# Second feed-forward layer of a hybrid decoder trunk: gate and up products by Strassen's scheme in seven of eleven pairs

## The chip, the cores and the metric

One core of one Trainium2 chip. Times are device microseconds of one launch. The core has TensorE (PE, with its weight loads PEld), VectorE (DVE), ScalarE (ACT), GpSimd (POOL) and SyncE (SP, which only issues transfers here). Timed runs are told by their median; the trace is of one further execution, the profiled one.

## The reference

Two decoder layers over 1040 tokens (16 learned meta tokens and 1024 of the input) with 1024 channels. The change touches only the feed-forward part of the second layer, the last thing before the final norm and the output; the output drops the 16 meta tokens:

```python
def swiglu_ffn(x, w_gate, w_up, w_down):
    return (jax.nn.silu(x @ w_gate) * (x @ w_up)) @ w_down
...
        hn = rms_norm(h, norm_ffn_pre[i])
        f = swiglu_ffn(hn, ffn_w_gate[i], ffn_w_up[i], ffn_w_down[i])
        h = h + rms_norm(f, norm_ffn_post[i])
    return h[:, N_META:]
```

The hidden width is 2816. Everything is float32.

## The kernel before

All activations are kept with channels on the 128 partitions and tokens along the free dimension, 8 channel tiles of 1040 tokens. A float32 product is made of three fp32r matmuls: each operand is a high part (rounded to fp32r) and a low part (the remainder), and high by high, low activation by high weight, and high activation by low weight are summed in PSUM (`gemm`, L829 to L835).

The feed-forward layer runs over 11 pairs (`PAIRS`), each of two 128-wide tiles of the hidden width. A pair has six slabs of weights of 128 x 1024 values: gate and up of its first tile (slots 0 and 1), of its second tile (slots 2 and 3), and two halves of the down weights (slots 4 and 5). SyncE brings slab after slab through `stage`, two buffers of 512 KB (`load`, L691 to L696). GpSimd splits each into its slot of `w_hi` and `w_lo` (`split`, L745 to L775; two operations a slab), as soon as TensorE's last reader of that slot is done.

TensorE works by three cuts of the tokens (in the second layer 336, 344 and 344 columns, without the meta tokens). In `hidden(i, c, f)` (L950) it makes gate and up of one tile for one cut, 2 x 8 x 3 = 48 matmuls, into banks 0 to 3. In `down(i, c)` (L966) it makes the 8 output tiles for one cut, 6 matmuls each, through the three banks 4 to 6. A pair is six `hidden` and then three `down`.

For every `hidden`, ScalarE takes the silu of the gate bank (L2001), VectorE multiplies it with the up bank (`step_product`, L2784), ScalarE makes the high part (L2005) and VectorE the low part (`step_low`, L2792). For every output tile of `down`, VectorE adds the bank to the accumulator `acc` (`add_down`, L2807), which frees the bank. Each engine executes its own list of instructions in order; semaphores tie the lists together. Pairs 1 to 8 are a counted loop, pairs 9 and 10 are written out, the last one interleaved with the final norm, for which ScalarE loads the residual (`norm_load`) before pair 1.

## Time and profile before

| | us |
|---|---|
| median of 3 runs | 2742.78 (2742.24 to 2745.63) |
| the profiled execution | 2744.15 |
| its span, first to last instruction | 2742.4 |
| mean granted TensorE clock | 0.992 |

The profile gives for every engine the time in which an instruction was executing, and for idle time what released the engine. Matmuls are pipelined, so the duration of one (320 ns) overlaps with its neighbours; what a matmul costs is the distance between starts.

### The profile page before, as it was taken

How to read it: one execution, taken by the hardware profiler on the slowest of the kernel's cores; microseconds unless marked ns; L12 is line 12 of the kernel's file. 1: busy time of each engine (PE TensorE's matmuls, PEld its weight loads, DVE VectorE, ACT ScalarE, POOL GpSimd, SP SyncE). 2: the span in 40 equal slices, each digit the busy share in tenths (PEclk: the TensorE clock that was granted, in tenths of full speed). 3: DMA queues.
4: the chain of work that ended last, by engine and by line, in shares of the span. 5: the costliest groups of instructions: out<-in, count | busy, mean ns of one | idle time of the engine just before them, and what ended most of it. 6: DMA issues, size and time to landing. Idle time of an engine off the chain costs nothing.

```text
span 2742.4 us, 44629 instructions
## 1 busy us (share of the span) xinstructions
PE 2669.3 (97%) x18033; PEld 2549.2 (93%) x18033; DVE 1266.0 (46%) x2119; ACT 626.1 (23%) x1108; POOL 1029.7 (38%) x467
## 2 busy tenths in 40 slices
PE   8999999989999999999999999999999999999998
PEld 7999788866999999999999889899899999999997
DVE  5666666566174444444442456711632222222225
ACT  4231333365252000000000332411520000000002
POOL 5444110035254444444333425052544444444431
PEclk9999999999999999999999999999999999999999
DMA  4236321120231222222223139641331111111112
GB/s 163 93 109 136 97 68 58 45 79 19 81 119 61 76 82 82 82 79 78 80 77 96 52 119 278 220 126 32 108 108 46 46 46 46 46 46 46 46 31 82
DMA packets 142549, 232.25 MB, mean 85 GB/s; under 512 B 34016, under 2 KB 104928, under 8 KB 140256
## 3 DMA queue, kind: packets, MB, share of 16 engines
q1 hardware_dynamic: 53552, 134.98, 16.2%
q10 hardware_dynamic: 88880, 95.59, 11.0%
q8 instruction: 87, 1.43, 0.2%
q14 instruction: 30, 0.25, 0.0%
HBM read 172.78 MB, written 61.96 MB: 86 GB/s over the span
## 4 chain that ended last, share of the span: by engine, by line
PE 87%; DVE 6%; ACT 2%; issue 2%; DMA 1%; POOL 1%; ACTq 0%; DVEq 0%; POOLq 0%
PE psum L833 24%; PE psum L834 24%; PE psum L835 24%; PE psum L922 2%; PE psum L1325 2%; PE psum L1299 1%; DVE area L2312 1%; DVE area L2279 1%; PE psum L1147 1%; DVE x_lo L2324 1%; PE psum L1168 1%; PE psum L1312 1%; PE psum L1417 1%; DVE area L2302 1%; DVE area L2289 1%
## 5 line engine op out<-in xcount | busy, mean ns | idle before, releaser
L833 PE MATMUL psum<-x_hi,w_hi 128*128 128x344 f32 (+2 forms) x3456 | 1125.5, 326 | 0.7 <-issue 0.7
L834 PE MATMUL psum<-x_lo,w_hi 128*128 128x344 f32 (+2 forms) x3456 | 1106.8, 320 | 0.0
L835 PE MATMUL psum<-x_hi,w_lo 128*128 128x344 f32 (+2 forms) x3456 | 1106.2, 320 | 0.0
L772 POOL TENSOR_TENSOR w_hi<-stage,const 128x1024 fp32r<-128x1024 f32 x193 | 483.7, 2506 | 1483.5 <-PE psum L835 1315.7
L833 PEld LDWEIGHTS psum<-x_hi,w_hi 128*128 128x128 f32 x3456 | 651.1, 188 | 11.2 <-issue 4.0
L834 PEld LDWEIGHTS psum<-x_lo,w_hi 128*128 128x128 f32 x3456 | 651.4, 188 | 3.3 <-issue 1.7
L835 PEld LDWEIGHTS psum<-x_hi,w_lo 128*128 128x128 f32 x3456 | 650.5, 188 | 0.0
L775 POOL TENSOR_TENSOR w_lo<-stage,w_hi 128x1024 fp32r<-128x1024 f32 x193 | 486.3, 2520 | 15.1
L2784 DVE TENSOR_TENSOR area<-area,psum 128x344 f32<-128x344 f32 (+2 forms) x132 | 67.6, 512 | 652.8 <-ACT area L2001 652.8
L833 PE MATMUL psum<-act_hi,w_hi 128*128 128x344 f32 (+2 forms) x1056 | 341.9, 324 | 7.6 <-DVE area L2807 6.2
L835 PE MATMUL psum<-act_hi,w_lo 128*128 128x344 f32 (+2 forms) x1056 | 337.0, 319 | 0.0
L834 PE MATMUL psum<-act_lo,w_hi 128*128 128x344 f32 (+2 forms) x1056 | 336.1, 318 | 0.0
L2001 ACT ACTIVATE area<-psum 128x344 f32<-128x344 f32 (+2 forms) x132 | 60.5, 459 | 1198.2 <-PE psum L835 1198.0
L2807 DVE TENSOR_TENSOR area<-area,psum 128x344 f32<-128x344 f32 (+2 forms) x480 | 242.6, 511 | 183.9 <-PE psum L835 181.7
L833 PEld LDWEIGHTS psum<-act_hi,w_hi 128*128 128x128 f32 x1056 | 198.6, 188 | 13.1 <-DVE area L2807 10.4
L834 PEld LDWEIGHTS psum<-act_lo,w_hi 128*128 128x128 f32 x1056 | 200.2, 190 | 0.2 <-issue 0.2
L835 PEld LDWEIGHTS psum<-act_hi,w_lo 128*128 128x128 f32 x1056 | 198.5, 188 | 0.0
L2390 DVE TENSOR_TENSOR area<-area 128x512 f32<-128x512 f32 (+7 forms) x282 | 171.0, 654 | 18.2 <-PE psum L1423 7.5
L2792 DVE TENSOR_TENSOR act_lo<-area,act_hi 128x344 fp32r<-128x344 f32 (+2 forms) x132 | 105.1, 796 | 75.8 <-ACT act_hi L2005 75.8
L922 PE MATMUL psum<-area,const 128*128 128x344 f32 (+2 forms) x248 | 84.7, 493 | 28.3 <-ACT area L1529 10.5
L922 PEld LDWEIGHTS psum<-area,const 128*128 128x128 f32 x248 | 49.7, 206 | 55.3 <-issue 31.2
L2005 ACT ACTIVATE act_hi<-area 128x344 fp32r<-128x344 f32 (+2 forms) x132 | 65.0, 492 | 83.9 <-DVE area L2784 83.9
(236 smaller groups left out, 2235.6 us busy)
## 6 DMA issues: line engine op xcount, KB each, us to landing
stage<-wstream SPq DMA_DIRECT2D x193, 512.0 KB, 3.6
s_set<-area ACTq DMA_DIRECT2D x8, 1600.0 KB, 7.1
proj<-area ACTq DMA_DIRECT2D x20, 520.0 KB, 2.7
area<-proj ACTq DMA_DIRECT2D x36, 256.0 KB, 3.9
resid<-area ACTq DMA_DIRECT2D x6, 1376.0 KB, 6.0
area<-resid ACTq DMA_DIRECT2D x6, 1376.0 KB, 10.4
area<-s SPq DMA_DIRECT2D x8, 1024.0 KB, 6.4
area<-proj ACTq DMA_DIRECT2D x12, 520.0 KB, 4.7
```

What stands on the lines that cost most here:

```text
L772: pool.tensor_tensor(per_block(w_hi[:, slot, :]), src, ones_block, ALU.mult).then_inc(high_split, 1)
L775: pool.tensor_tensor(per_block(w_lo[:, slot, :]), src, per_block(w_hi[:, slot, :]).bitcast(F32), ALU.subtract).then_inc(split_done, 1)
L833: mm(out[:, 0:n], w_hi[:, slot, wk], hi[:, xk, a:a + n], start=first, stop=False)
L834: mm(out[:, 0:n], w_hi[:, slot, wk], lo[:, xk, a:a + n], start=False, stop=False)
L835: return mm(out[:, 0:n], w_lo[:, slot, wk], hi[:, xk, a:a + n], start=False, stop=last)
L922: last = mm(sums[:, 0:n], ones, sq[k // 4][:, k % 4, 0:n], start=(k == 0), stop=(k == planes - 1))
L2001: A(gate[st % 2][:, 0:n], bank[2 * (st % 2)][:, 0:n], ACT.Silu).then_inc(silu_done, 1)
L2005: A(act_hi[:, st % 2, a:a + n], f[st % 2][:, 0:n], ACT.Copy).then_inc(act_high, 1)
L2390: tt = lambda o, a, b, op: ch(V.tensor_tensor(o, a, b, op))
L2784: V.tensor_tensor(f[st % 2][:, 0:n], gate[st % 2][:, 0:n], bank[2 * (st % 2) + 1][:, 0:n], mul).then_inc(act_f32, 1)
L2792: V.tensor_tensor(act_lo[:, st % 2, a:a + n], f[st % 2][:, 0:n], act_hi[:, st % 2, a:a + n].bitcast(F32), sub).then_inc(act_ready, 1)
L2807: last = V.tensor_copy(o, src) if first else V.tensor_tensor(o, o, src, add)
```

## The change

Pairs 0 and 1 of the second feed-forward layer stay as they are. Then come seven pairs as 14 sets (one 128-wide tile of gate and up each), then two pairs as the last two were. In the code after, the order of the layer is pair 0, pair 1, `sw_products`, pair 2, pair 3 (their weights are the last slabs, whatever their number).

In a set, the weights are a 2 x 2 block matrix: rows gate and up, columns the two halves of the channels; a11, a12 of gate, a21, a22 of up, each 128 x 512 values. The activations are a 2 x 2 matrix of channel halves and token halves (512 tokens each). Winograd's form of Strassen's scheme needs 7 products in place of 8, with four sums over weights for each set (GpSimd: a21 + a22, a11 - a21, their combination with a11, and a12 minus that) and four over activations made once (T1 to T4, VectorE: three, two, three and three operations of 128 x 2048 elements).

Each product is 4 channel tiles x 3 matmuls of 512 columns. Products 1, 6, 7 and 4 accumulate one after another in one bank, which ScalarE copies out after 1, 6 and 7; product 2 has a bank of its own, products 5 and 3 share one; each of the three kinds is there twice, by the parity of the set. The copies and VectorE's additions give gate and up of both token halves. Down is made for two sets at once: 16 groups of 6 matmuls of 512 columns through banks 6 and 7.

Weights arrive as half slabs of 256 KB in four raw buffers (the halves of `stage`); two of these places, one of them shared with a sum, also take the down weights, four blocks a pair. ScalarE makes the high parts (`sw_high`) up to five blocks ahead of TensorE, GpSimd the low parts (`sw_low`), in a ring of six blocks in slots 0 to 2. T4's high and low parts lie in slots 4 and 5, T3's high part in slot 3. The order of the blocks:

```diff
+for _s in range(SW_SETS):
+    SW_ORDER += [(1, _s)] if _s == 0 or _s % 2 else []
+    SW_ORDER += [(5, _s), (6, _s), (2, _s), (7, _s)]
+    if _s % 2 == 0 and _s:
+        SW_ORDER += [(0, 4 * (_s // 2 - 1) + d) for d in range(4)]
+    elif _s % 2 and _s + 1 < SW_SETS:
+        SW_ORDER += [(1, _s + 1)]
+    SW_ORDER += [(4, _s), (3, _s)]
+SW_ORDER += [(0, 4 * (SW_PAIRS - 1) + d) for d in range(4)]
```

SyncE's loads of a set:

```diff
+                    for t in range(SW_SETS):
+                        q = t // 2 - 1 if t % 2 == 0 else t // 2
+                        downs = t and (t % 2 == 0 or t + 1 == SW_SETS)
+                        if downs:
+                            sp.wait_ge(*sw_at("ready", SW_BLOCK[5, t] + 1))
+                            sw_load("d1", 4 * q + 1)
+                        if t + 1 < SW_SETS:
+                            sp.wait_ge(*sw_at("sums", 4 * t + 4))
+                            sw_load("a11", t + 1)
+                        sp.wait_ge(*sw_at("ready", SW_BLOCK[7, t] + 1))
+                        if downs:
+                            sw_load("d0", 4 * q)
+                            sw_down_late(q)
+                        if t + 1 < SW_SETS:
+                            if downs:
+                                sp.wait_ge(*sw_at("ready", SW_BLOCK[0, 4 * q + 2] + 1))
+                            sw_load("a21", t + 1)
+                            sp.wait_ge(*sw_at("ready", SW_BLOCK[4, t] + 1))
+                            sw_load("a22", t + 1)
+                            sp.wait_ge(*sw_at("ready", SW_BLOCK[3, t] + 1))
+                            sw_load("a12", t + 1)
```

`sw_down_late` loads the third and fourth down block when the low halves of the first and second are made. GpSimd's list:

```diff
+                for t in range(SW_SETS):
+                    pool.wait_ge(*sw_at("a21", 16 * (t + 1)))
+                    pool.wait_ge(*sw_at("a22", 16 * (t + 1)))
+                    sw_sum(sw_s1sum, a21, a22, ALU.add)
+                    pool.wait_ge(*sw_at("a11", 16 * (t + 1)))
+                    sw_sum(a21, a11, a21, ALU.subtract)
+                    if t == 0 or t % 2:
+                        sw_low(1, t)
+                    pool.wait_ge(*sw_at("sums", 4 * t + 1))
+                    sw_sum(a11, sw_s1sum, a11, ALU.subtract)
+                    sw_low(5, t)
+                    sw_low(6, t)
+                    sw_low(2, t)
+                    pool.wait_ge(*sw_at("sums", 4 * t + 3))
+                    sw_sum(a12, a12, a11, ALU.subtract)
+                    sw_low(7, t)
...
+                    sw_low(4, t)
+                    sw_low(3, t)
```

TensorE's list, where each `sw_product` first waits for its block's low part:

```diff
+                for t in range(SW_SETS):
+                    if t == 0 or t % 2:
+                        sw_p1(t)
...
+                    sw_product(5, t, sw_c(t), lambda k: sw_t12[:, 0, k, :], lambda k: sw_t12[:, 1, k, :], True)
+                    pe.wait_ge(*sw_at("copied", 3 * t + 1))
...
+                    sw_product(6, t, sw_a(t), lambda k: sw_t12[:, 2, k, :], lambda k: sw_t12[:, 3, k, :], False)
...
+                    sw_product(2, t, sw_b(t), *sw_x(1, 0), True)
+                    pe.wait_ge(*sw_at("copied", 3 * t + 2))
...
+                    sw_product(7, t, sw_a(t), lambda k: sw_t3_hi[k // 2][:, k % 2, :], lambda k: sw_t3_lo[:, k, :], False)
+                    if t % 2 == 0 and t:
+                        sw_down(t // 2 - 1)
+                    elif t % 2 and t + 1 < SW_SETS:
+                        sw_p1(t + 1)
+                    pe.wait_ge(*sw_at("copied", 3 * t + 3))
...
+                sw_down(SW_PAIRS - 1)
```

ScalarE's list for a set:

```diff
+                    sw_high(SW_BLOCK[6, t] + 5)
+                    if t % 2 == 0 and t:
+                        sw_act_high(t - 1, 1)
+                    if t:
+                        act.wait_ge(*sw_at("act_low", 2 * t))
+                    sw_copy(sw_s2, 6, t)
+                    sw_high(SW_BLOCK[2, t] + 5)
+                    sw_high(SW_BLOCK[7, t] + 5)
+                    if t:
+                        act.wait_ge(*sw_at("f1", t))
+                    sw_copy(sw_s3, 7, t)
+                    sw_silu(t, 0)
```

VectorE's list in pair 1, where `sw_t1`, `sw_t2`, `sw_t3_sum` and `sw_t4_sum` make the activation sums and the `low` functions their low parts:

```diff
+                    step(1, 0)
+                    sw_t1()
+                    step(1, 1)
+                    sw_t2()
+                    step(1, 2)
+                    sw_t_low(0)
+                    sw_t_low(1)
+                    step(1, 3)
+                    sw_t3_sum()
+                    step(1, 4)
+                    step(1, 5)
+                    sw_t3_low()
+                    sw_t4_sum()
+                    add_down(1, 0)
+                    add_down(1, 1)
+                    add_down(1, 2, tiles=range(0, 4))
+                    sw_t4_low(0)
+                    add_down(1, 2, tiles=range(4, KT))
+                    sw_t4_low(1)
+                    sw_sets()
```

On GpSimd, the splits of pair 2 wait for the last product, and those of slots 1 and 2 for the first half and the whole of the last down. ScalarE's loads of the residual now come after the last product.

## Rows read from the trace of the kernel before

**Rows 1.** The page: busy us (share) xinstructions of each engine.

```profile
PE 2669.3 (97%) x18033; PEld 2549.2 (93%) x18033; DVE 1266.0 (46%) x2119; ACT 626.1 (23%) x1108; POOL 1029.7 (38%) x467
```

**Rows 2.** Window of one pair: length; PE, PEld, DVE, ACT, POOL busy; PEclk, DMA, GB/s.

```profile
2151.55:2219.75 68.20, 67.71 (x434) 67.44 (x433) 19.98 (x36) 5.68 (x12) 29.05 (x13) 1.00 0.15 46
```

**Rows 3.** Chain that ended last, around one down stage: start, us, operation.

```profile
2151.55 0.47 ACT area L2001
...
2154.20 0.50 DVE area L2807
2154.75 0.42 PE psum L833
...
2219.75 0.47 ACT area L2001
```

**Rows 4.** Timeline, TensorE, one hidden group of 48 matmuls, and 352 columns.

```profile
2106.34 0.31 PE L833 MATMUL psum<-x_hi,w_hi 128*128 128x336 f32 x1
...
2113.74 0.32 PE L833 MATMUL psum<-x_hi,w_hi 128*128 128x336 f32 x1
...
1019.84 0.32 PE L833 MATMUL psum<-x_hi,w_hi 128*128 128x352 f32 x1
...
1021.76 0.32 PE L833 MATMUL psum<-x_hi,w_hi 128*128 128x352 f32 x1
```

**Rows 5.** Timeline, weight loads of 512-column float32 matmuls (scores).

```profile
670.74 0.19 PEld L1299 LDWEIGHTS psum<-area 128*128 128x128 f32 x1 [0.24 <-issue]
671.17 0.19 PEld L1299 LDWEIGHTS psum<-area 128*128 128x128 f32 x1 [0.24 <-issue]
```

**Rows 6.** Groups by form: busy us, mean ns, idle before them.

```profile
L2996 DVE TENSOR_TENSOR x_lo<-area,x_hi 128x1024 fp32r<-128x1024 f32 x8 | 9.6, 1224 | 19.9 <-ACT x_hi L2190 19.6 <-DVE area L2390 0.3
...
L2578 DVE TENSOR_TENSOR area<-area 128x512 f32<-128x512 f32 x9 | 6.2, 690 | 0.0
...
L2663 DVE TENSOR_TENSOR x_lo<-dn_result,x_hi 128x2080 fp32r<-128x2080 f32 x2 | 4.7, 2341 | 0.0
...
L1925 ACT ACTIVATE area<-psum 128x512 f32<-128x512 f32 x32 | 18.2, 596 | 10.2 <-PE psum L1312 10.2
...
L2190 ACT ACTIVATE x_hi<-area 128x1024 fp32r<-128x1024 f32 x8 | 8.4, 1057 | 0.6 <-ACT spare_slots L2130 0.5
...
L1759 ACT ACTIVATE area<-area 128x512 f32<-128x512 f32 x9 | 5.7, 631 | 0.3
...
L775 POOL TENSOR_TENSOR w_lo<-stage,w_hi 128x1024 fp32r<-128x1024 f32 x193 | 486.3, 2520 | 15.1
```

**Rows 7.** DMA issues: queue, count, KB each, median us to landing.

```profile
stage<-wstream SPq DMA_DIRECT2D x193, 512.0 KB, 3.6
...
area<-s SPq DMA_DIRECT2D x8, 512.0 KB, 9.4
...
const<-const_in SPq DMA_DIRECT2D x1, 128.0 KB, 2.2
```

**Rows 8.** Timeline, VectorE and GpSimd together.

```profile
1949.34 2.39 POOL L775 TENSOR_TENSOR w_lo<-stage,w_hi 128x1024 fp32r<-128x1024 f32 x1
...
1949.63 3.54 DVE L2289 TENSOR_TENSOR area<-area 128x1376 f32<-128x1376 f32 x1
...
1955.14 1.75 DVE L2289 TENSOR_TENSOR area<-area 128x1376 f32<-128x1376 f32 x1
1955.52 3.58 POOL L775 TENSOR_TENSOR w_lo<-stage,w_hi 128x1024 fp32r<-128x1024 f32 x1
```

**Rows 9.** Stretches around an idle TensorE: us, PE busy (matmuls), PEclk, DMA.

```profile
1956.00:1960.60 4.60, 0.00 (x0) 0.98 0.53 188
1960.60:1964.00 3.40, 3.30 (x6) 0.52 1.00 312
1964.00:1968.00 4.00, 4.00 (x25) 1.00 0.41 115
```

**Rows 10.** Timeline, GpSimd: splitting one pair's slots.

```profile
2144.04 2.40 POOL L772 TENSOR_TENSOR w_hi<-stage,const 128x1024 fp32r<-128x1024 f32 x1 [27.75 <-PE psum L835]
```

More of the change, by code:

```diff
@@ L497, in trunk, with sw_at @@
             "loaded0", "loaded1", "stay_masked", "beta_masked", "z", "stay", "beta", "w", "w_t", "wt_sb", "o", "o_hi", "o_lo")}
+        sw = {k: sem("sw_" + k) for k in ("a11", "a12", "a21", "a22", "d0", "d1")}
+        behind_attention = {"down_done": "o", "sums": "stay_masked", "ready": "beta_masked", "high": "stay",
+                            "copied": "beta", "silu": "o_hi", "c11": "w", "c22": "o_lo"}
+        behind_delta = {"product": "ks", "act_high": "eg", "t_high": "vn_sb", "c12": "rhs", "f0": "qd", "f1": "kb_eg",
+                        "act_low": "q_scaled", "down_free": "qk", "t_sum": "expo", "t_ready": "kq"}
+        sw.update({k: sk[x] for k, x in behind_attention.items()})
+        sw.update({k: dn[x] for k, x in behind_delta.items()})
+        def sw_at(k, n):
+            return sw[k], n + (HEADS * BLOCKS if k in behind_attention else BLOCKS if k in behind_delta else 0)
         gu_done = sem("gu_done")
@@ L943, in build_k, with sw_product @@
                 last.then_inc(s5["k"], 1)
+            def sw_product(kind, t, out, hi, lo, first):
+                n = SW_BLOCK[kind, t]
+                slot, at = sw_place(n)
+                pe.wait_ge(*sw_at("ready", n + 1))
+                for k in range(4):
+                    wk = slice(at + k * P, at + k * P + P)
+                    mm(out, w_hi[:, slot, wk], hi(k), start=first and k == 0, stop=False, skip_group_check=True)
+                    mm(out, w_hi[:, slot, wk], lo(k), start=False, stop=False, skip_group_check=True)
+                    last = mm(out, w_lo[:, slot, wk], hi(k), start=False, stop=k == 3, skip_group_check=True)
+                last.then_inc(sw["product"], 1)
@@ L982, in pair @@
                         hidden(i, c, 1)
-                end = PAIRS - 1
+                end = 3 if layer else PAIRS - 1
                 hidden(0, 0, 0, 3 * r)
@@ new lines, in sw_copy, with sw_copy1, sw_silu @@
+            def sw_copy(out, kind, t):
+                act.wait_ge(*sw_at("product", SW_PRODUCT[kind, t]))
+                A(out, sw_a(t), ACT.Copy).then_inc(sw["copied"], 1)
+            def sw_copy1(t):
+                if t > 1:
+                    act.wait_ge(*sw_at("act_low", 2 * t - 3))
+                else:
+                    act.wait_ge(*sw_at("t_ready", 5))
+                sw_copy(sw_s1[t % 2], 1, t)
+            def sw_silu(t, h):
+                buf = sw_s2 if h else sw_s1[t % 2]
+                act.wait_ge(*sw_at("c12" if h else "c11", t + 1))
+                A(buf, buf, ACT.Silu).then_inc(sw["silu"], 1)
@@ L2005, in step @@
                     A(act_hi[:, st % 2, a:a + n], f[st % 2][:, 0:n], ACT.Copy).then_inc(act_high, 1)
[L2007 removed]
+                end = 3 if layer else PAIRS - 1
                 zb = s5_build_views(carve, A1)
@@ L2808, in add_down @@
                         last.then_inc(down_free, 1)
-                end = PAIRS - 1
+                end = 3 if layer else PAIRS - 1
                 step_product(0, 0)
```

326 lines of the change are left out of this document (299 added, 27 removed).

## The prediction

> **What bounds the kernel.** I read the page first: TensorE is busy for 97% of the span, the other engines for less than half [rows 1]. The window of one pair shows the same inside the layer that changes: 68.2 us a pair, TensorE 67.7, VectorE 20.0, ScalarE 5.7, GpSimd 29.0, clock 1.00 [rows 2]. The chain of waits repeats every 68.2 us and leaves TensorE at one place, the start of the down stage: two late accumulator additions hold it idle for about 0.5 us [rows 3]. So the layer's time is a number of matmuls times their spacing. A pair has 288 hidden and 144 down matmuls; 432 into 67.6 us is 156.5 ns. Fewer columns through TensorE are worth their full time, as long as the work that prepares the new operands stays beside it.
>
> The timeline gives the spacing by size: 48 intervals at 336 columns in 7.40 us, 154.2 ns; 12 at 352 in 1.92 us, 160.0 ns [rows 4]. That is columns at 2.4 GHz plus 14.2 and 13.3 ns.
>
> **Removed.** Seven pairs of 68.2 us: 477.4 us.
>
> **Matmuls added.** A set (one 128-wide tile of gate and up) has 7 products of 4 channel tiles by 3 matmuls, 84 at 512 columns; 14 sets make 1176. Down takes 16 groups of 6, 96 at 512 columns, seven times: 672. Together 1848. No fp32r matmul of 512 columns is in the trace. Lower bound: the float32 matmuls of 512 columns, two passes each, have their weight loads 0.43 us apart with 0.24 us idle between loads [rows 5], so a pass is 215 ns, and the load is hidden. Upper bound: columns at 2.4 GHz plus the full 14 ns, 227 ns; proportional scaling of 160.0 gives 233. The slope of rows 4 (5.8 ns over 16 columns, 0.36 ns a column) gives 218 at 512. I take 218, since the excess shrinks with size and is gone in rows 5: 1848 x 0.218 = 402.9 us. The ends are 397 and 430 us.
> The Trainium skill ("TensorE: Matmul & The Clock Gate", on the 56 ns gap) has warm matmuls start N/2.4 + 2.5 ns apart, 215.8 ns at 512; by that the sum would be 4 us lower, but for 344 columns it would have 145.8 ns, and no size of this layer shows that.
>
> **Work beside TensorE.** In a pair GpSimd has 8 sums and 18 low halves at 512 columns. A 1024-column split takes 2.39 us when nothing is in its way [rows 8]; half is 1.2, I take 1.3 (ends 1.2 and 2.4): 34 us of 57.6. ScalarE has 18 high halves, 4 activation highs (0.65 each, from 631 ns at 512 and 1057 at 1024), 6 bank copies and 4 silus (0.6, from 596): 20 us [rows 6]. VectorE has 30 operations at 0.69: 21 us. None is the bound by total. The two residual loads of the last norm move on ScalarE's queue from before pair 1 to after the last product; two pairs still follow, so they cost nothing. The counted loops become straight-line code, for which no row has a price; I take nothing, and the upper end of the range holds a few us for it. Of moved work, GpSimd's splitting of seven pairs (29 us each) disappears; its cover was idle time anyway [rows 10]. The loads stay on SP, 12 of 256 KB a pair in place of 6 of 512: their issue is hidden behind SP's waits; landings lie between 2.2 us (128 KB) and 3.6 us (512 KB) [rows 7], I take 2.7.
>
> **The waits inside a set.** Products 1, 6, 7, 4 accumulate in one bank and are copied between, with one product (12 x 0.218 = 2.62 us) on another bank to cover each copy of 0.6 us. In front of the copy of 6 ScalarE has the high half for product 3, waiting for sum 4; in front of the copy of 7, the high half for the next set's product 6, waiting for its third sum. Following GpSimd's order in an odd set (a22 reloaded after the low half of 4, then sums 1, 2, 3), that third sum ends about 12.0 us after the set began; the copy of 7 is wanted by 15.7, so it has some 2.3 us to spare. I cost odd sets at nothing: this order covers them.
>
> Even sets from the third on (six of them) also take four down blocks through two buffers. Chain, from the end of product 1 of that set: copy and high half of 7, low half, ready at 3.3 us; load d, 6.2; high 6.9; low 8.2; second load in the same buffer, 11.1; high 11.8; ScalarE only then makes the activation high of the last set, 12.5; VectorE's low half, 13.2, or 13.9 behind GpSimd; copy of 6, 14.6. TensorE wants product 7 five products later, 13.1. So it is late by 1.5 us: 9 us in all. Ends: 0.5 us each at 2.2 us landings (3 us), 3.3 each at 3.6 (20 us).
>
> **VectorE against GpSimd.** Rows 8 decide the entry. A VectorE operation with both inputs in SBUF, 1.6 us alone, issued just after a GpSimd operation began, took 3.54 us and ended 1.4 us after it; the other way round, GpSimd's took 3.58 in place of 2.39. They take turns, whole instruction by whole instruction.
>
> **Entry.** In pair 1 VectorE makes T1, T2, T3 between its steps: three, two and three operations on 2048 elements, 2.3 us each [rows 6], in steps of 7.5 us with 1.0 of old work. T1, 6.9 us and behind at most two GpSimd operations of the remaining split, still ends before TensorE needs the product after next; cost 0, a few us if it does not. But the low half of T3 and all of T4 stand between the last step and the first accumulator addition of down(1). ScalarE finishes the T3 highs at 3.6 us (silu, wait, high, two of 1.06); VectorE then has 2 x 1.22 + 3 x 2.3 = 9.3 us, and GpSimd at that moment starts seven operations of its ring, of which four or so come between: 5.2. The first addition ends near 18.7 us; TensorE ran out of its three banks at 2.7. Idle 16.0, less the 0.6 of before: 15.4 us. Ends: 10 without turns, 17 with five. Then the clock: after 4.6 us without a matmul the granted clock was 0.52 (the 1.2 GHz level) for 3.4 us, then 1.00 again [rows 9], about 1.7 us of work lost; ends 0 and 4. Entry 17.1.
> The low half of T4 stands among the last additions (2.3 us for each half, covered by three banks), and the first copy waits for it: ready about 3.7 us after the down stage, needed by 5.2.
>
> **Exit.** After the last down, slots 2 and 3 are still to be split: 4 x 2.4 = 9.7 us, against 7.3 us of hidden work on slots 0 and 1: 2.4 us idle.
>
> **Sum.** 402.9 + 9 + 17.1 + 2.4 = 431.4, against 477.4: 46.0 us less. The profiled execution took 2744.15 us (span 2742.4), 1.4 above the median; from the median of 2742.8 that gives 2697 us.
>
> **Rivals.**
> A, the 14 ns stay on every 512-column matmul (227 ns). For: each size of this layer has them. Against: rows 5. 1848 x 9 = 16.6 us more: 2713.
> B, landings as slow as the whole slab's 3.6 us, or a turn lost at each activation low half: 11 to 20 us more, 2708 to 2717.
> C, cheap seams: the d chain hidden, few turns at the entry, no clock loss: 9 + 5 + 1.7 less, 2682.
> D, slower than before: single raw buffers make every set wait for its reloads. Place: the two d loads in a row in even sets, and a22 before sum 1 in odd ones. With a landing x = 2.7 + d, even sets lose 2d more, odd ones d - 2.3: 12d + 7(d - 2.3). This passes 46 us at d = 3.3, a landing of 6.0 us. One 512 KB kind of load on the same queue took 9.4 us [rows 7], which would give 2808. Against: in this layer nothing else loads at this time, DMA share 0.15 [rows 2].
> E, Strassen's saving is real but eaten, within 5 us of before: that needs A, B and a late sum at once.
>
> **Chances.** Forecast 0.48, A 0.18, B 0.15, C 0.12, D 0.05, E 0.02. A measurement here can tell 0.2%, 5.5 us, from no change; all but D and E lie beyond it: faster 0.93, same 0.02, slower 0.05. The range runs from 2684, near C, to 2720, past A and B.
>
> **What the profile after would show.** Right: spacing of the x and w matmuls at 218 ns, no idle in odd sets, about 1.5 us before product 7 in even ones with the ScalarE copy as releaser, one gap of some 16 us at the first accumulator addition after pair 1, one clock dip behind it, 2 to 3 us idle before the second hidden group of pair 2, two sets and a down in 59 us. Wrong: spacing of 227 or more; product 6, 7 or 4 waiting for ScalarE in every set; TensorE waiting on GpSimd's low halves; the gap at the entry missing, or further ones in pair 1 because T1 to T3 push the steps back.

## The result, and the profile after

Before, 2742.24 us (median of five runs beside the changed kernel, 2739.94 to 2745.63); after, 2727.84 us (five runs, 2723.1 to 2731.6). The ratio is 0.9942, with a 95% interval of 0.993 to 0.9953: faster, by 14.4 us or 0.5%. The forecast was 2697, 46 us less than before; the range ended at 2720 and does not hold the result. The profiled execution has a span of 2725.6 us against 2742.4, and all spans below are of profiled executions.

The page after, busy time of each engine (as [rows 1]):

```profile
PE 2632.7 (97%) x16857; PEld 2430.4 (89%) x16857; DVE 1328.6 (49%) x2094; ACT 722.4 (27%) x1254; POOL 1074.9 (39%) x565
```

TensorE has 1176 matmuls fewer (18033 before) and 36.6 us less busy time; the span is 16.8 us shorter, so 19.8 us of idle time are new.

The window of one Strassen pair (two sets and one down stage, which make one cycle), from the start of one down stage on (as [rows 2]: length; PE, PEld, DVE, ACT, POOL busy; clock, DMA share, GB/s):

```profile
2238.67:2300.11 61.44, 61.44 (x266) 49.74 (x265) 23.07 (x30) 18.40 (x32) 34.13 (x27) 1.00 0.16 52
```

61.44 us in place of 68.2, TensorE busy in all of it, at a granted clock of 1.00. A cycle has 264 matmuls, so they start about 232 ns apart and not 218. VectorE, ScalarE and GpSimd are at 23, 18 and 34 us, which the prediction had as 21, 20 and 34. The weight loads, busy for 99% of a pair's window before, are busy for 81% now, so they have room.

TensorE in the timeline, the first matmul of the same down stage and the first one behind it (start, us, operation; as [rows 4]):

```profile
2238.67 0.39 PE L1150 MATMUL psum<-act_hi,w_hi 128*128 128x512 f32 x1
...
2260.97 0.39 PE L1125 MATMUL psum<-w_hi 128*128 128x512 f32 x1
```

22.30 us for 96 matmuls: 232.3 ns each, without one idle moment. That number times 1848 is 429 us. It isn't quite a constant: of the six down stages that have nothing to wait for, four take 22.30 us and two 22.00, with the same instructions, and over five whole cycles (306.02 us for 1320 matmuls) the mean is 231.8 ns.

What TensorE waits for from 1950 us to the end (line waited for: us in total, times, the longest):

```profile
PE psum L1006 <- DVE area L3254: 16.5, 4, 14.7
PE psum L1150 <- DVE act_lo L3189: 5.9, 1, 5.9
PE psum L1095 <- DVE area L2674: 5.5, 1, 5.5
PE psum L1006 <- POOL w_lo L900: 2.5, 1, 2.5
PE psum L1125 <- ACT area L2279: 1.4, 2, 0.7
```

14.7 us is the entry, behind T4. 5.9 us is a wait that the prediction doesn't have: the last down stage waits for the low half of the last set's second activation. 2.5 us is the exit. The 5.5 us belong to the norm in front of this layer's products and were there before. The copies of ScalarE (L2279), forecast as 1.5 us in each of six even sets, cost 1.4 us in all, and none of it in those sets: both waits are of product 4 for the copy of product 7, in the first set and, at 2526.42, in the last one. In the other sets a down stage or a product 1 stands between the two; here nothing does.

```profile
2138.50 0.50 PE L1125 MATMUL psum<-w_hi 128*128 128x512 f32 x1 [0.69 <-ACT area L2279]
```

Windows at the entry and at the last down stage (columns as above):

```profile
2084.00:2102.00 18.00, 3.30 (x21) 3.03 (x21) 14.97 (x9) 5.56 (x9) 13.63 (x5) 0.72 0.00 0
2102.00:2108.00 6.00, 6.00 (x29) 6.00 (x30) 2.52 (x6) 0.00 (x0) 2.64 (x3) 0.69 0.26 89
...
2537.00:2563.00 26.00, 24.88 (x99) 20.12 (x100) 11.62 (x17) 0.00 (x0) 5.43 (x4) 0.89 0.43 147
```

After the 14.7 and the 5.9 us of idle time the granted clock is below 1.00 for a while, as in [rows 9]. At the entry 0.69 over 6 us is 1.9 us of work lost. The last down stage runs from 2538.12 us (below) to the first matmul of pair 2:

```profile
2562.56 0.32 PE L1006 MATMUL psum<-x_hi,w_hi 128*128 128x336 f32 x1
```

That is 24.44 us for 96 matmuls that take 22.30 elsewhere: 2.1 us lost.

The entry in the timeline (start, us, engine, operation; in brackets the idle time before it and what ended it):

```profile
2087.81 1.23 DVE L3178 TENSOR_TENSOR sw_t_lo<-const,w_hi 128x1024 fp32r<-128x1024 f32 x1 [1.38 <-ACT w_lo L2309]
...
2089.07 2.17 DVE L3180 TENSOR_TENSOR sw_t_lo<-const,w_lo 128x1024 fp32r<-128x1024 f32 x1
...
2091.16 3.35 DVE L3152 TENSOR_TENSOR area<-x_hi,sw_t 128x2048 f32<-128x2048 f32 x1
2092.32 3.31 POOL L932 TENSOR_TENSOR w_lo<-area,w_hi 128x512 fp32r<-128x512 f32 x1
...
2094.54 3.23 DVE L3155 TENSOR_TENSOR area<-area,sw_t 128x2048 f32<-128x2048 f32 x1
...
2101.18 1.33 DVE L3254 TENSOR_TENSOR area<-area,psum 128x336 f32<-128x336 f32 x3
2101.74 0.65 PE L1006 MATMUL psum<-act_hi,w_hi 128*128 128x336 f32 x1 [14.70 <-DVE area L3254]
```

Two low halves and three sums stand between the last step of pair 1 and the first accumulator addition, as read from the diff. All but the first also take turns with GpSimd: 3.23 to 3.35 us for an operation that takes 2.3 alone [rows 6], and GpSimd's 512-column operation takes 3.31 where the mean of the 28 of its kind is 1.46. The five take 13.2 us together (2087.81 to 2101.04), 9.3 if each were alone.

The wait ahead of the last down stage:

```profile
2532.28 0.69 DVE L3214 TENSOR_TENSOR area<-area,psum 128x512 f32<-128x512 f32 x1 [0.65 <-PE psum L1127]
...
2533.00 0.63 ACT L2293 ACTIVATE area<-area 128x512 f32<-128x512 f32 x1 [2.10 <-DVE area L3214]
2533.66 1.64 DVE L3217 TENSOR_TENSOR area<-area 128x512 f32<-128x512 f32 x1 [0.70 <-ACT area L2293]
2534.83 2.68 POOL L900 TENSOR_TENSOR w_lo<-stage,w_hi 128x1024 fp32r<-128x1024 f32 x1
2535.34 0.63 ACT L2302 ACTIVATE act_hi<-area 128x512 fp32r<-128x512 f32 x1 [1.71 <-DVE area L3217]
...
2536.00 2.06 DVE L3189 TENSOR_TENSOR act_lo<-area,act_hi 128x512 fp32r<-128x512 f32 x1 [0.69 <-ACT act_hi L2302]
...
2538.12 0.80 PE L1150 MATMUL psum<-act_hi,w_hi 128*128 128x512 f32 x1 [5.87 <-DVE act_lo L3189]
```

Bank addition, silu, product, high half, low half: a chain of five operations after the last product, of which VectorE's product (1.64 against 0.69) and low half (2.06) also wait behind GpSimd. In the other sets the next products stand between; behind the last set there are none. The Trainium skill ("SBUF — State Buffer", on the port that VectorE and GpSimd share) says that a VectorE operation with two inputs in SBUF and a GpSimd operation that reads SBUF exclude each other for whole instructions. The rows here and [rows 8] agree: 1.64 and 2.06 us for operations of 0.69.

The account of the spans, from the first matmul of each stage to the first of the next (us):

| stage | before | after | |
|---|---|---|---|
| up to the end of the 5.5 us wait | 1960.7 | 1960.1 | -0.6 |
| pairs 0 and 1, up to the down stage of pair 1 | 122.5 | 124.1 | +1.6 |
| down stage of pair 1 (the entry) | 23.2 | 39.5 | +16.4 |
| the seven pairs | 477.4 | 438.9 | -38.5 |
| first matmul of pair 2 to the end (the exit) | 158.7 | 163.1 | +4.4 |
| span | 2742.4 | 2725.6 | -16.8 |

The 438.9 us are about 429 for matmuls, 5.9 idle and 2.1 of clock at the last down stage, and 1.4 for the two copies. The 4.4 us of the exit are the 2.5 us wait and 1.7 us of clock behind it (0.66 granted over 5 us). Of the 1.6 us in pairs 0 and 1 some 1.3 are not the change's: behind the same 5.5 us wait the granted clock was 0.59 over the first 7 us of work, and 0.77 before. So a wait's price in clock differs from one execution to the next.

### The profile page after: what moved, and what is told of

It is laid out like the page before. It is cut to its first block, busy times and chain, and to the rows that moved or that the text cites. A ratio compares the mean times of both kernels' runs of the same rounds, so it can differ in the third digit from the quotient of the medians.

```text
span 2725.6 us, 41801 instructions
## 1 busy us (share of the span) xinstructions
PE 2632.7 (97%) x16857; PEld 2430.4 (89%) x16857; DVE 1328.6 (49%) x2094; ACT 722.4 (27%) x1254; POOL 1074.9 (39%) x565
## 4 chain that ended last, share of the span: by engine, by line
PE 86%; DVE 7%; ACT 2%; issue 2%; POOL 1%; DMA 1%; ACTq 0%; POOLq 0%; DVEq 0%
PE psum L1006 19%; PE psum L1007 18%; PE psum L1008 18%; PE psum L1125 3%; PE psum L1126 3%; PE psum L1127 3%; PE psum L1095 2%; PE psum L1151 2%; PE psum L1150 2%; PE psum L1152 2%; PE psum L1585 2%; PE psum L1559 1%; DVE area L2684 1%; DVE area L2651 1%; PE psum L1407 1%
## 5 line engine op out<-in xcount | busy, mean ns | idle before, releaser
L1006 PE MATMUL psum<-x_hi,w_hi 128*128 128x344 f32 (+2 forms) x2784 | 912.8, 328 | 3.2 <-POOL w_lo L900 2.5
L1007 PE MATMUL psum<-x_lo,w_hi 128*128 128x344 f32 (+2 forms) x2784 | 894.1, 321 | 0.0
L1008 PE MATMUL psum<-x_hi,w_lo 128*128 128x344 f32 (+2 forms) x2784 | 892.5, 321 | 0.0
L1006 PEld LDWEIGHTS psum<-x_hi,w_hi 128*128 128x128 f32 x2784 | 525.5, 189 | 14.0 <-issue 4.0
L1007 PEld LDWEIGHTS psum<-x_lo,w_hi 128*128 128x128 f32 x2784 | 525.6, 189 | 3.3 <-issue 1.7
L1008 PEld LDWEIGHTS psum<-x_hi,w_lo 128*128 128x128 f32 x2784 | 525.3, 189 | 0.0
L1006 PE MATMUL psum<-act_hi,w_hi 128*128 128x344 f32 (+2 forms) x720 | 234.8, 326 | 18.9 <-DVE area L3254 17.4
L1008 PE MATMUL psum<-act_hi,w_lo 128*128 128x344 f32 (+2 forms) x720 | 230.9, 321 | 0.0
L1007 PE MATMUL psum<-act_lo,w_hi 128*128 128x344 f32 (+2 forms) x720 | 230.4, 320 | 0.0
L932 POOL TENSOR_TENSOR w_lo<-stage,w_hi 128x512 fp32r<-128x512 f32 x98 | 134.7, 1378 | 208.4 <-ACT w_hi L2274 208.2
## 6 DMA issues: line engine op xcount, KB each, us to landing
area<-resid ACTq DMA_DIRECT2D x6, 1376.0 KB, 10.4
```

Of the source, the lines that this page charges most:

```text
L932: pool.tensor_tensor(w_lo[:, slot, cols], src, w_hi[:, slot, cols].bitcast(F32), ALU.subtract).then_inc(sw["ready"], 1)
L1006: mm(out[:, 0:n], w_hi[:, slot, wk], hi[:, xk, a:a + n], start=first, stop=False)
L1007: mm(out[:, 0:n], w_hi[:, slot, wk], lo[:, xk, a:a + n], start=False, stop=False)
L1008: return mm(out[:, 0:n], w_lo[:, slot, wk], hi[:, xk, a:a + n], start=False, stop=last)
```

## The experiments

Two questions were open: why the matmuls are 232 ns apart (26 of the 29 us missed), and whether the three waits are what they seem. The kernels m1 to m5 go after the first, v1 to v7, versions of the changed kernel, after the waits and then the first again. Theory N said that TensorE alone would start 512-column matmuls 216 ns apart and its neighbours slow it down; its rivals were a fixed cost in each matmul, a cost proportional to columns, and the data. m1 to m5 leave out the whole trunk: they only load, round and stream, and each is read from one profiled execution.

Most of the v kernels' gains are a few us, and medians of four or five runs scatter by as much, the clock behind waits included. So here is each one's profiled execution by the stages of the account (us):

| | down stage of pair 1 | seven pairs | pair 2 to the end |
|---|---|---|---|
| before | 23.2 | 477.4 | 158.7 |
| changed kernel | 39.5 | 438.9 | 163.1 |
| v1, entry | 25.2 | 439.2 | 163.1 |
| v2, down order | 39.1 | 436.4 | 161.6 |
| v5, exit | 39.1 | 438.8 | 158.8 |
| v3, all three | 25.2 | 436.5 | 158.8 |
| v4, v3 and first additions | 25.2 | 432.7 | 158.8 |
| v6, v4 with good offsets | 25.3 | 431.2 | 158.7 |
| v7, v4 with bad offsets | 25.2 | 431.5 | 159.0 |

### m1: TensorE alone, by size and type

```python
r512 = lambda o, c, k, a, b: pe.matmul(o[:, 0:512], w_r[:, c], x_r[:, k, cut(512)], start=a, stop=b)
stretch(r512)   # 96 matmuls; then 432, 344, 256 columns, zeros, bf16, plain float32, one weight tile
```

> Only TensorE works: ten stretches of 96 matmuls each, every one with a new 128-column weight load except the last stretch (same weights and same columns each time), no other engine active. Nothing of the trunk is computed. In the changed kernel 512-column fp32r matmuls started 232 ns apart, against 154 ns at 336, 157 at 344 and 160 at 352. Theory P (the moving fp32r columns are taken at about 2.2 per ns, in proportion): 512, 432, 344 and 256 columns give 232, 196, 157 and 116 ns; bfloat16, half the bytes, 216 or less. Theory C (columns at 2.4 per ns plus a fixed gap of 14 to 19 ns for each matmul): 232, 196, 160 and 123 ns, bfloat16 at 512 also 230. Theory D (the gap comes from what the operands hold, as a power limit would): the stretch of zeros goes down to 216 ns. Theory N (the gap comes from the other engines' work on the memory): 512 columns give 216 ns here, where nothing else runs. Plain float32 in two passes: 430 ns at 512 as in the trace of before if P and C are both wrong for it.

One line's instructions in each stretch (durations min/median/max, first and last start):

```profile
L435 PE MATMUL psum<-x_r,w_r x96: 389/389/389, 38.2 to 59.7; 128*128 128x512 f32 x96
...
L441 PE MATMUL psum<-x_r,w_r x96: 278/283/283, 93.5 to 104.8; 128*128 128x256 f32 x96
...
L443 PE MATMUL psum<-x_zero,w_r x96: 388/389/397, 105.0 to 126.5; 128*128 128x512 f32 x96
...
L447 PE MATMUL psum<-x_bf,w_bf x96: 309/309/309, 147.5 to 161.3; 128*128 128x344 bf16 x96
...
L449 PE MATMUL psum<-x,w x192: 592/592/592, 161.5 to 243.5; 128*128 128x512 f32 x192
```

First to last start over 95 intervals, read to 0.1 us and so to about 1 ns: 226.3 ns at 512, 153.7 at 344, 119 at 256; 195.8 at 432. Zeros take the same 226.3, so it isn't the data. One weight tile and one set of columns again and again have the same median distance of 227. Columns at 2.4 GHz leave 13.0, 10.4, 12.3 and (432) 15.8 ns: a roughly fixed part, and no proportional one. bf16 is 145.3 at 344, which leaves 2. So the extra belongs to fp32r matmuls, and it doesn't shrink with size. Of the theories C is right in kind, though not for bf16, and P and D fell. What makes the fixed part isn't shown: with the type changes not only the moving operand but also the recorded duration of a weight load, 188 ns in fp32r and 98 in bf16. Theory N's 216 ns for TensorE alone fell: 10 of its 16 ns are there without neighbours, and m2 asks for the rest.

Plain float32 is recorded as two instructions a matmul, each with its own weight load, 429 ns apart (82.0 us over 191), so a matmul of 512 columns takes 858 ns. [Rows 5] are such instructions. The prediction took their 0.43 us for a whole matmul and for two passes of 215; what happens inside a record the trace doesn't show.

The Trainium skill ("TensorE: Matmul & The Clock Gate", on the 56 ns gap) has N/2.4 + 2.5 ns. The bf16 stretch agrees (145.8 against 145.3); for fp32r no run does.

### m2: with its neighbours

The same operands in stretches of 192, with ScalarE, VectorE, GpSimd, the DMA queues, and all of them beside it; then high and low parts in turn.

> TensorE runs stretches of 192 fp32r matmuls of 512 columns (the trunk is left out): alone, then beside ScalarE copying, VectorE adding, GpSimd subtracting, 512 KB loads two at a time, then all four; then alone the kernel's own pattern of three matmuls over high and low tensors, at 512 and at 344 columns. Alone they started 226 ns apart in the first such kernel, 232 ns in the changed kernel. Theory N (the last 6 ns come from other engines or transfers reading SBUF): alone 226, one of the stretches with a neighbour 232 or more, the pattern 226. Theory O (they come from the pattern: two stationary and two moving tensors in turn): all neighbours 226, the pattern 232 at 512 and 157 at 344, against 154 alone before.

Windows (columns as above), alone, with all four, high and low parts in turn:

```profile
59.80:103.30 43.50, 43.50 (x194) 36.02 (x193) 0.00 (x0) 0.00 (x0) 0.00 (x0) 1.00 0.00 1
...
277.40:320.90 43.50, 43.50 (x194) 36.02 (x193) 43.34 (x27) 31.38 (x60) 43.30 (x26) 1.00 0.50 169
320.90:364.40 43.50, 43.50 (x194) 36.02 (x192) 6.76 (x4) 0.00 (x0) 7.91 (x5) 1.00 0.00 1
```

43.5 us per 192, 226.6 ns, whatever runs beside (43.5 or 43.6 in each of the four stretches with one neighbour too). Neighbours are out, and so is the pattern of three operands (theory O). 5.7 ns of the kernel's 232.3 are still unexplained.

### m3: tensors of the kernel's shapes and places

x, activations and weights with the kernel's own shapes, in the kernel's order in SBUF:

```diff
...
-        x_hi = sb("x_hi", [P, 4, 512], F32R)
...
-        w_hi = sb("w_hi", [P, 1024], F32R)
+        x_hi = sb("x_hi", [P, KT, T], F32R)
...
+        act_hi = sb("act_hi", [P, 2, T], F32R)
...
+        w_hi = sb("w_hi", [P, SLOTS, 1024], F32R)
...
```

> TensorE alone again (the trunk is left out), with tensors of the kernel's own shapes and places: eleven stretches of 192 matmuls. In order: 512 columns from column 0 in four planes and one slot of weights (twice); from column 16 and from column 528 in eight planes and three slots; activation tensors in groups of six; high by high, high by low and low by high each by itself; 344 columns from 352; 352 columns from 0; 512 from 16 again. No neighbour and no pattern of three moved the 226.5 ns of small tensors, while the changed kernel shows 226 to 235 ns by operand. Theory L (the place of the operands in SBUF sets the last 6 ns): the stretches differ among each other, those on x_hi and x_lo at 230 ns or more, 157 ns at 344. Rival (something else of the large kernel, as its instruction supply): all 512-column stretches at 226 to 227, 344 at 153.

Windows (length; PE busy; clock, DMA share, GB/s): activations; x high by w high; x high by w low; 344 columns (x low by w high, left out, is 44.48 too):

```profile
227.34:271.91 44.57, 44.57 (x193) 1.00 0.00 0
271.91:316.39 44.48, 44.48 (x194) 1.00 0.00 1
...
360.87:405.35 44.48, 44.48 (x194) 1.00 0.00 1
405.35:435.43 30.08, 30.08 (x193) 1.00 0.00 1
```

231.7 ns, from column 0 as from 16 or 528, and 232.1 for the activations: the kernel's number, with nothing beside TensorE. At 344 columns it is 156.7 instead of m1's 153.7, and near the 156.5 that the 336 and 344 columns of the layer before take on average. Theory L held: the rest of the extra comes from where the operands lie. What in the place does it, m3 can't say.

### m4 and m5: which property of the place

One tensor of 38912 elements a partition, and only offsets change:

```python
a = at + i % planes * step
last = mm(psum[:, i // 12 % 8, 0:n], buf[:, w + k * wstep:w + k * wstep + P],
          buf[:, a:a + n], i % 12 == 0, i % 12 == 11)
```

> One large fp32r tensor of 38912 elements a partition; every stretch takes 192 matmuls of 512 columns (both operands high parts), and only the offsets of the two operands inside it differ, in elements: x 0 with weights 2048 (twice, and once more at the end), then weights 18008-like far (18000) and very far (37008), both operands in the middle, both at the end, x planes 1376 apart with weights at 6000, with weights at 12000, x at 16, then weights ahead of x with x at 18000 and at 35008, one plane of x only, weight tiles 1024 apart. The trunk is left out. Theory S (distance or address sets it): the near stretches keep 226.5 ns a matmul (43.5 us per 192), those with the operands far apart or the planes 1376 apart take 231.7 (44.5 us), and the list shows which of the three (distance of the operands, address, stride of the planes) does it. Rival K (the kind of tensor or of fill): all stretches are alike, at 226.5 or at 231.7, and the offsets do nothing; then the 5 ns between the two earlier kernels come from something else in them.

x at 0 with weights at 2048, at 18000, and x at 35008 with weights at 0:

```profile
L424 PE MATMUL psum<-buf x192: 388/389/389, 96.1 to 139.4; 128*128 128x512 f32 x192
L425 PE MATMUL psum<-buf x192: 393/396/398, 139.6 to 184.2; 128*128 128x512 f32 x192
...
L433 PE MATMUL psum<-buf x192: 387/389/397, 492.7 to 536.1; 128*128 128x512 f32 x192
```

226.6, 233.3 and 227.1 ns (start of a stretch to the start of the next, over 192). So the distance doesn't decide: the second farthest pair is as fast as the nearest. The slow ones have in common that their offset isn't a multiple of 64 elements. Rival K fell, since offsets alone change the spacing; theory S was right in that and not in the properties it named. m5 sweeps the offset.

> The same large tensor, four planes of x 512 elements apart from element 0, and the weights at 4096 + d elements, with d = 0, 16, 32, 64, 80, 128, 192, 256, 320, 384, 448, 480, 496; then d = 80 again with the weights one plane, 4096 and 12288 elements further off; then x moved by 80 as well, and x alone. 192 matmuls of 512 columns each; the trunk is left out. Theory F (the offset of the weights against the moving operand, modulo one plane of 2048 bytes, sets the extra): d = 0 gives 226.6 ns, d = 64 to 144 about 233, d = 320 about 227 and d = 432 to 448 about 229; the three repeats of d = 80 agree within 1 ns, moving both by 80 gives 226.6 again, and x alone by 80 gives another value. Rival G (the absolute address of the weights): moving both gives 233 like moving the weights alone, or the three repeats of d = 80 differ. Rival H (something that drifts over the run): no order in d, and neighbours differ by chance.

Offsets d of 0, 16 and 64; then d = 80 a further 12288 elements off, and x moved by 80 as well:

```profile
L424 PE MATMUL psum<-buf x192: 388/389/389, 95.8 to 139.1; 128*128 128x512 f32 x192
L425 PE MATMUL psum<-buf x192: 390/396/398, 139.4 to 183.9; 128*128 128x512 f32 x192
...
L427 PE MATMUL psum<-buf x192: 388/389/389, 228.8 to 272.1; 128*128 128x512 f32 x192
...
L439 PE MATMUL psum<-buf x192: 393/396/398, 756.4 to 801.0; 128*128 128x512 f32 x192
L440 PE MATMUL psum<-buf x192: 388/389/398, 801.2 to 844.5; 128*128 128x512 f32 x192
```

In order 227.1, 233.3, 226.6, 233.3 and 227.1 ns. All of d = 64, 128, 192, 256, 320, 384, 448 give 226.6 or 227.1; 16 and 80 give 233.3, 32 and 480 give 232.3 and 232.8, 496 gives 228.6. Theory F holds in kind and was wrong in its period: it is 256 bytes and not 2048, so the forecasts for 64, 128 and 448 fell, and those for 80 and 320 agree. Moving both operands keeps the fast value, so the absolute address (rival G) is out. The kernel's x planes are 1040 elements apart, 16 more than a multiple of 64, and run through all four offsets; their mean in the sweep is (226.6 + 233.3 + 232.3 + 228.6) / 4 = 230.2, and m3 has 231.7 from any column. So 1.5 of the last 5 ns are not explained by the sweep, though two stretches of m4 that mix two offsets come within 0.5 ns of theirs.

### v1: the entry undone

T4 in six half operations between the accumulator additions of down(1), the low half of T3 behind it:

```diff
-                    sw_t3_low()
-                    sw_t4_sum()
-                    add_down(1, 0)
-                    add_down(1, 1)
+                    add_down(1, 0, tiles=range(0, 4))
+                    sw_t4_piece(0)
+                    add_down(1, 0, tiles=range(4, 7))
+                    sw_t4_piece(1)
...
```

> The changed kernel with one thing moved: VectorE's three operations for T4 are cut in halves and put between the accumulator additions of down(1), and the low half of T3 goes behind them. My theory: the 14.7 us idle at the first addition and the clock dip behind it go, a few short waits for banks stay; 12 to 15 us less than the changed kernel, about 2713 to 2716. Rival (the time returns, since VectorE has 20 us of work in a 23 us stage and takes turns with GpSimd): the idle time is spread over the down stage, 0 to 6 us less.

2714.89 us (2711.9 to 2716.84), ratio to before 0.9899 (0.9882 to 0.9916): 13.0 us less than the changed kernel, as forecast. The down stage of pair 1 takes 25.2 us instead of 39.5. The waits:

```profile
PE psum L1150 <- DVE act_lo L3201: 5.9, 1, 5.9
...
PE psum L1006 <- DVE area L3266: 3.3, 7, 0.7
```

TensorE's waits for accumulator additions were 16.5 us in four places, 14.7 of it in one, and are 3.3 in seven; the others are as they were. The work that the entry paid for is the same; only its place in VectorE's list has changed.

### v2: the last down stage in another order

All groups of the first token half ahead of those of the second, so that only the latter need the last low half:

```diff
-                pe.wait_ge(*sw_at("act_low", 4 * q + 4))
+                pe.wait_ge(*sw_at("act_low", 4 * q + 3))
...
-                    for m in range(4):
-                        for h in range(2):
+                    for h in range(2):
+                        if h and not half:
+                            pe.wait_ge(*sw_at("act_low", 4 * q + 4))
+                        for m in range(4):
```

> The changed kernel with one thing moved: in each down stage of two sets, within a half the four groups of the first token half come before the four of the second, and only those wait for the last set's second activation half. My theory: the 5.9 us wait before the last down and the half-clock time behind it go, 6 to 9 us less than the changed kernel, about 2719 to 2722; the six other downs do not change. Rival (the wait only moves behind the first four groups, 5.6 us later): under 2 us less.

2723.58 us (2722.78 to 2730.41), ratio 0.9941 (0.9921 to 0.9961). By the medians that is 4.3 less, half of what I expected, but the ratio is that of the changed kernel (0.9942), so the timed runs alone show no gain. The trace does: the seven pairs take 2.5 us less. (Its exit is 1.5 us shorter too, with the same 2.5 us wait: this time the granted clock behind it was 1.00.) The wait and the timeline say why it isn't more:

```profile
PE psum L1152 <- DVE area L3199: 3.8, 1, 3.8
```

```profile
2535.37 2.05 DVE L3191 TENSOR_TENSOR act_lo<-area,act_hi 128x512 fp32r<-128x512 f32 x1 [0.70 <-ACT act_hi L2304]
...
2537.35 1.27 DVE L3199 TENSOR_TENSOR area<-area,psum 128x512 f32<-128x512 f32 x2
2538.08 0.79 PE L1152 MATMUL psum<-act_hi,w_hi 128*128 128x512 f32 x1 [3.77 <-DVE area L3199]
```

TensorE starts two groups earlier, fills both down banks, and then waits for the additions that free them, which stand in VectorE's list behind the same low half.

### v5, v3: the exit alone, and all three

v5 has pair 2's slabs loaded and split in the order of slots 0, 3, 1, 2, 4, 5, so that slot 3 no longer stands behind the end of the last down stage:

> The changed kernel with only the order of pair 2's slabs turned (slots 0, 3, 1, 2, 4, 5). Theory: the 2.5 us wait on GpSimd's last split and the 3.4 us at half clock behind it go: 3 to 5 us less than the changed kernel, 2723 to 2725, with the 14.7 and 5.9 us waits as they were. Rival: the wait was cover for something else (the accumulator additions), under 1 us.

2723.97 us (2719.22 to 2724.34), ratio 0.9923 (0.9907 to 0.994): 3.9 less by the medians. Its ratio interval overlaps the changed kernel's; in the trace the part from pair 2 on is 4.3 us shorter, as long as before the change. The 2.5 us are gone from the waits, 14.7 and 5.9 stay; the rest is the clock behind that wait. v3 is v1, v2 and v5 together:

> Both of the former, and pair 2 after the sets gets its slabs in the order of slots 0, 3, 1, 2, 4, 5, so that only one slab is split after the last down. My theory: the parts add up, and the 2.5 us wait of pair 2 with its clock dip goes too: 22 to 28 us less than the changed kernel, 2700 to 2706. Rival (they share one slack, so that one takes what the other gave): under 18 us.

2706.99 us (2703.63 to 2709.27), ratio 0.9868 (0.9852 to 0.9885): 20.9 less, and the single gains sum to 21.1. They add up, in the trace stage by stage too. I had expected 22 to 28, with v2's share twice what it was.

### v4: the first additions ahead

v3, and in VectorE's list the first two additions of the last down stage ahead of the product and of the low half:

```diff
+                    if t + 1 == SW_SETS:
+                        sw_add_down(SW_PAIRS - 1, range(0, 1))
                     V.tensor_tensor(sw_s2, sw_s2, sw_s3, mul).then_inc(sw["f1"], 1)
+                    if t + 1 == SW_SETS:
+                        sw_add_down(SW_PAIRS - 1, range(1, 2))
                     sw_act_low(t, 1)
```

> The version with the three seams changed, and in VectorE's list the first two additions of the last down moved ahead of the last set's second activation product and its low half. In the down-order version TensorE still stood 3.8 us at the last down, on the first addition, which was queued behind that chain. My theory: that wait and the clock dip behind it go, 3 to 6 us less than the version before it (2707.0), about 2701 to 2704. Rival (the low half then comes so late that the second token half waits for it): within 1.5 us of it.

2702.29 us (2699.58 to 2704.35), ratio to before 0.9848 (0.9832 to 0.9865), 4.7 less than v3 by the medians, 3.8 in the trace's seven pairs. Two of the waits that are left, the entry's and the last down stage's:

```profile
PE psum L1013 <- DVE area L3280: 3.4, 7, 0.8
...
PE psum L1159 <- DVE area L3219: 1.1, 1, 1.1
```

The 5.9 us of the changed kernel (3.8 in v3) have become 1.1, and the mean clock is 0.993 instead of 0.987. What v2 missed was the bank additions.

### v6, v7: the offsets in the kernel

v4 with unused columns between the tensors, so that the offsets are good (v6) or bad (v7) for T1, T2, T4 and the activations:

```diff
...
+        sb("pad0", [P, 48])
         act_hi = sb("act_hi", [P, 2, T], F32R)
+        sb("pad1", [P, 32])
         act_lo = sb("act_lo", [P, 2, T], F32R)
+        sb("pad2", [P, 48])
...
         small = sb("small", [P, N_SMALL])
+        sb("pad3", [P, 8])
```

> The best version so far with unused columns between the tensors, so that the offset between a weight tile and the moving operand, modulo 64 elements (256 bytes), is 0 for T1, T2, T4 and for the first of the two activation planes (in both its halves and parts; 48 for the second, which was 228.8 ns in the sweep); x stays as it is, with planes 1040 elements apart that pass through all four offsets. Theory F (that offset sets the extra): the T products fall from about 233.7 ns a matmul to 227, the down stages from 232 to about 228, the x products stay at 232 to 233; some 450 matmuls by 6.5 ns and 672 by 4 ns are 5 to 6 us less than the version without the columns: 2696 to 2698. Rival (the offset is at work only where TensorE runs alone in its small kernel): spacing and time unchanged, 2701 to 2703.

> The same unused columns in other amounts: the offset is 16 for T1, T2 and T4 and 16 or 32 for the activation planes, the two slow offsets of the sweep. Theory F: T products at 233 (as without the columns), down stages at 233, so 2702 to 2704, and 6 us above the version with the good offsets on the same chip. Rival (unused columns help or hurt by themselves, or nothing does): the two versions take the same time.

v6 takes 2699.51 us (2696.09 to 2703.28), ratio 0.9838 (0.9824 to 0.9852); v7 2705.36 (2700.09 to 2706.98), ratio 0.986 (0.9843 to 0.9878). The medians lie 5.9 us apart the way theory F has it, each about 1.5 us above its forecast, but the intervals overlap, and the two profiled spans are 2701.1 and 2701.7. In the stage that the offsets touch, the seven pairs, they take 431.2 and 431.5 us, and v4 432.7: the bad offsets gain nearly as much on v4 as the good ones, and theory F's 6 us between the two aren't there. The single products say more. First and last start of 24 matmuls on T tiles, in the changed kernel:

```profile
2269.29 0.40 PE L1125 MATMUL psum<-sw_t,w_hi 128*128 128x512 f32 x1
...
2274.66 0.40 PE L1127 MATMUL psum<-sw_t,w_lo 128*128 128x512 f32 x1
```

and in v6:

```profile
2256.71 0.40 PE L1139 MATMUL psum<-sw_t,w_hi 128*128 128x512 f32 x1
...
2261.93 0.39 PE L1141 MATMUL psum<-sw_t,w_lo 128*128 128x512 f32 x1
```

23 intervals in 5.37 and in 5.22 us: 233.5 and 227.0 ns, as forecast; in v7 they stay at 233. But the down stages didn't follow, and v7's are the fastest (first to last start of the 96 matmuls: v4 22.06 us, v6 22.10, v7 21.96; F has 21.7 for v6 and 22.1 for v7), and the x products, which were not touched, went up by about 1 ns in v6. A cycle is 61.3 us in v4 and 61.1 in v6. For a stretch with one offset the sweep's rule holds inside the kernel; for operands that change their offset from matmul to matmul it doesn't give the sum, and what does is open.

## Why the prediction was wrong

**The spacing (missed by 26.4 us, the main error).** The step was "so a pass is 215 ns, and the load is hidden", and then "I take 218, since the excess shrinks with size and is gone in rows 5". Measured: 232.3. Both reasons fell. Rows 5 are plain float32 instructions, two of 429 ns to a matmul (m1), so 215 ns isn't a spacing that they show, and they say nothing of fp32r. And the slope of rows 4, 5.8 ns over 16 columns, came from two sizes next to each other; over m1's 256 columns it is 107.4 ns, 0.42 a column, which is 2.4 GHz and leaves the fixed part standing. m1 and m2 give the fixed part as 13 ns at 512 columns: that is rival A, 227 ns, and carries 16.6 of the 26.4 us. m3 gives 5 more for the place of the operands, which no rival had. Proportional scaling, 233, was the nearest by number and by luck, as m1 shows no such law. The ends 397 and 430 held the truth at their edge, but the range of the sum stopped at "past A and B" and didn't carry the upper one.

**The wait before the last down stage (5.9 us and 2.1 of clock, not priced).** The prediction followed the down stages inside the sets, where five products hide the activation's chain, and never asked what the last one has in front of it. v2 and v4 show the wait and its price: both edits together take the seven pairs from 438.9 to 432.7 us (9.0 by the medians).

**The even sets (9 us forecast, next to nothing measured).** The chain is there and was priced 1 us too long: counted from the end of product 1 the copy of 6 ends 13.3 to 13.9 us later in the six sets, where 14.6 was forecast (the loads landed in a median of 2.6 us, not 2.7; the rest I didn't follow). The products that cover it last 13.7 at 232 ns, not 13.1, so product 7 starts with 0.05 to 0.4 us to spare. At 218 ns, with the same chain, it would have waited for some 0.2 to 0.8 us in each set (an estimate from these figures): the slower TensorE hid what a faster one would have shown. Rivals B and D fell with it. The 1.4 us measured for copies is another gap of the prediction: it had a product on another bank cover each copy, and in the first and the last set none stands between 7 and 4.

**The entry (17.1 forecast, 16.4 measured).** Right in its mechanism, and its parts are near too: VectorE's five operations begin 3.5 us after ScalarE's silu does (3.6 forecast) and lose 3.9 us to turns with GpSimd (5.2 forecast), so the idle time is 14.7 us where 16.0 was expected. The clock adds 1.9 (1.7 forecast). v1 confirms the cause: 13.0 us back by moving T4.

**The exit (2.4 forecast, 2.5 measured).** Right, but its clock wasn't priced: the exit costs 4.4 us, and v5 gets 3.9 to 4.3 back.

**Costed at nothing:** odd sets, T1 to T3 in pair 1, the straight-line code and the moved residual loads show no wait of TensorE of more than 0.4 us beyond those of before, the copy in the last set apart. Right. No rival holds the number: A gives 2713 and B at most 2717. The range shut out its own upper end for the spacing: 430 in place of 402.9 alone gives 2724.

## What to carry to other kernels

Take the spacing of a new matmul size from rows of the same type and pass, and when none exists carry both ends of it to the range: a few ns times 1848 matmuls outweighed every wait here. When a loop's stages hide each other's chains, price the last turn by itself, because behind it nothing follows. And work that has to be done early belongs between the operations that free the banks, in pieces shorter than the banks last: the entry's down stage was 16.4 us longer with T4 in one block, and 2.0 with T4 in pieces. And when a version gains less than the runs scatter, compare the same stage in the traces: by medians v6 and v7 are 5.9 us apart, by the stage that differs 0.3.

## What the hardware showed that I had not expected

- An fp32r matmul starts 10 to 16 ns later than its columns at 2.4 GHz allow, 13 at 512 and 12 at 256 columns; a bf16 one 2 ns later (m1). At 512 columns the weight loads have room (busy for 36.0 of 43.5 us in m2), at 344 they are busy throughout (30.08 of 30.08 us in m3).
- Beside DMA traffic of 169 GB/s and three busy engines TensorE's spacing doesn't change: 226.6 ns (m2).
- The offset between weight tile and moving operand, modulo 256 bytes, is worth up to 6.7 ns of 226.6 (m5), and 6.5 in the kernel's T products (v6). It was swept in steps of 64 bytes. With tiles 1040 elements apart all four offsets come up; a plane of 1088 would keep one, which wasn't tried. Why the x products and the down stages, which mix offsets, don't follow the sweep stays open, and so whether the rule is worth any time in this kernel.
- A wait of one length can cost clock or not: behind the exit's 2.5 us the granted clock was 0.66 over 5 us in the changed kernel and in v1, and 1.00 in v2.
- The best version, v6, takes 2699.5 us, and v4 2702.3 without unused columns; which of the two is faster these runs don't decide. Both beat the changed kernel's 2727.8 and the 2742.3 of before.
